# Expert products that read x from SBUF, and expert sums kept in PSUM for a whole stage

## The edit

The copy of the normalised x of the unit's tile into two PSUM banks is gone, and the product reads x from `xn` in SBUF. The two banks become a second pair of sums, so each of a stage's two tiles has its own pair. PE starts these sums with the tile's first head of a stage and goes on adding to them over all eight heads. DVE adds them to `h` once for each tile and stage instead of once for each unit. Semaphore counts follow; the attention of stage 0 uses the same banks under their new names.

```diff
-        acc = [ctx.enter_context(nc.psum_tensor(f"acc{c}", [P, BANK], F32)) for c in range(HALVES)]
-        x_cur = ctx.enter_context(nc.psum_tensor("x_cur", [P, D], F32))
+
+        acc = [[ctx.enter_context(nc.psum_tensor(f"acc{t}{c}", [P, BANK], F32)) for c in range(HALVES)] for t in range(NT)]
...
-                    act.wait_ge(acc_added, UNITS * s)
+                    act.wait_ge(acc_added, NT * s)
...
             def unit(n, k0, k1):
 
-                if k0 == 0:
-                    pe.wait_ge(acc_added, n)
+                s, j = divmod(n, UNITS)
+                t, first, last = n % NT, j < NT, j >= UNITS - NT
+                if k0 == 0 and first and s:
+                    pe.wait_ge(acc_added, NT * (s - 1) + t + 1)
...
-                        ins = pe.matmul(acc[c][g * GROUP_ROWS:(g + 1) * GROUP_ROWS, :], weight[:, octet_of(k), :],
-                                        v_ring[:, k % SLOTS, c * BANK:(c + 1) * BANK], start=(k < GROUPS),
-                                        stop=(k >= TOPK - GROUPS), skip_group_check=True)
+                        ins = pe.matmul(acc[t][c][g * GROUP_ROWS:(g + 1) * GROUP_ROWS, :], weight[:, octet_of(k), :],
+                                        v_ring[:, k % SLOTS, c * BANK:(c + 1) * BANK], start=(first and k < GROUPS),
+                                        stop=(last and k >= TOPK - GROUPS), skip_group_check=True)
...
             def products(n, k0, k1):
 
-                if k0 == 0:
-                    step = counted()
-                    step(dve.tensor_copy(x_cur[:], xn[:, tile_of(n), :]))
                 for k in range(k0, k1):
                     dve.wait_ge(u_landed[k % SLOTS], 16 * (2 * n + k // SLOTS + 1))
                     row = u_ring[:, k % SLOTS, :]
-                    dve.tensor_tensor_reduce(row, row, x_cur[:], 1.0, 0.0, ALU.mult, ALU.add,
+                    dve.tensor_tensor_reduce(row, row, xn[:, tile_of(n), :], 1.0, 0.0, ALU.mult, ALU.add,
                                              hid[:, n % 2, k:k + 1]).then_inc(u_slots_free, 1)
 
-            def add_unit(n):
+            def add_tile(n):
 
                 dve.wait_ge(v_slots_free, (n + 1) * TOPK + SLOTS)
                 for c in range(HALVES):
                     part = h[:, tile_of(n), c * BANK:(c + 1) * BANK]
-                    ins = dve.tensor_tensor(part, acc[c][:], part, ALU.add)
+                    ins = dve.tensor_tensor(part, acc[n % NT][c][:], part, ALU.add)
                 ins.then_inc(acc_added, 1)
...
-                if n >= 2:
-                    add_unit(n - 2)
+                if n >= UNITS and j < NT:
+                    add_tile(n - NT)
```

More of the change, by code:

```diff
@@ L216, in build @@
         v_sets = [v_tok, u_ring[:, 0, 2 * NS:3 * NS].rearrange("p (t c) -> p t c", c=P)]
-        o_banks = {0: x_cur[:, 0:NS], 1: o_part}
-        z_banks = {0: [z_own[:], acc[0][:]], 1: [z_own[:]] * 2}
-        t_banks = {0: [t_own[:], acc[1][:]], 1: [t_own[:]] * 2}
+        o_banks = {0: acc[1][0][:, 0:NS], 1: o_part}
+        z_banks = {0: [z_own[:], acc[0][0][:]], 1: [z_own[:]] * 2}
+        t_banks = {0: [t_own[:], acc[0][1][:]], 1: [t_own[:]] * 2}
         x_landed = [sem("x_landed0"), sem("x_landed1")]
@@ L409, in _ @@
                     for t in range(NT):
-                        sp.wait_ge(acc_added, n - NT + t)
+                        sp.wait_ge(acc_added, NT * (n // UNITS - 1) + t + 1)
                         sp.dma_start(out_tiles[t], h[:, t, :]).then_inc(out_stored, 16)
             for t in range(NT):
-                sp.wait_ge(acc_added, ALL_UNITS - NT + t + 1)
+                sp.wait_ge(acc_added, NT * (STAGES - 1) + t + 1)
                 sp.dma_start(out_tiles[NT + t], h[:, NT + t, :]).then_inc(out_stored, 16)
@@ L940, in first_pair @@
                     project_v0(0, i + 1, [1])
-                output(0, i, 0, [t_own[:], acc[1][:]])
+                output(0, i, 0, [t_own[:], acc[0][1][:]])
                 if more:
                     pe.wait_ge(proj_copied, i * PROJ + 2 * PROJ)
-                output(0, i, 1, [x_cur[:, BANK:D], vo_bank[:]])
+                output(0, i, 1, [acc[1][1][:], vo_bank[:]])
             project_q0(0, 0)
@@ L1276, in _ @@
                     stick0(0, i, u)
-                add_output(0, i, 0, [t_own[:], acc[1][:]])
-                add_output(0, i, 1, [x_cur[:, BANK:D], vo_bank[:]])
+                add_output(0, i, 0, [t_own[:], acc[0][1][:]])
+                add_output(0, i, 1, [acc[1][1][:], vo_bank[:]])
             norm(1, 0, 1, peer_gain_landed, 16)
@@ L1351, in _ @@
             coefficients(ALL_UNITS - 1)
-            add_unit(ALL_UNITS - 2)
-            add_unit(ALL_UNITS - 1)
+            add_tile(ALL_UNITS - 2)
+            add_tile(ALL_UNITS - 1)
 _INS = ['x', 'sb_norm', 'sb_w_qkv', 'sb_w_o', 'sw_norm', 'sw_w_qkv', 'sw_q_gain', 'sw_k_gain', 'sw_sinks', 'sw_w_o',
```

## What the kernel has to compute

```python
def peer(x, w_query, sub_keys, expert_u, expert_v):
    q = (xt @ w_query).reshape(T, PEER_HEADS, 2, PEER_HALF)
    sc = jnp.einsum('thpc,hpnc->thpn', q, sub_keys)
    ...                                   # top 16 of 128 x 128 pairs -> expert, gate = softmax
    def chunk(args):
        xc, ec, gc = args
        h = jnp.einsum('cd,chkd->chk', xc, expert_u[ec])
        coef = gc * jax.nn.gelu(h)
        return jnp.einsum('chk,chkd->cd', coef, expert_v[ec])
...
for i in range(DEPTH):
    h = h + attention_i(rmsnorm(h, ...))
    h = h + peer(rmsnorm(h, ffn_norm[i]), ...)
```

## Where the time went without the edit

| | before |
|---|---|
| time, median of 3 runs | 3208.03 us (3206.65 to 3210.51) |
| the profiled execution's own time | 3212.76 us |
| its span | 3210.9 us |
| busy: PE, DVE, ACT, POOL | 75%, 73%, 20%, 61% |
| granted PE clock, mean | 0.914 |
| DMA over the span | 1178.68 MB, mean 367 GB/s; the gathers' queue holds 86.2% of 16 engines' span |
| products, DVE | 1024, mean 1217 ns |
| gathers, POOL | 1024 of u, mean 947 ns; 1024 of v, mean 952 ns |

### Its profile

One profiled execution on the slowest core, in us unless ns is written; L12 is line 12 of the kernel. 1 busy time (PEld: TensorE's weight loads), 2 busy tenths in 40 slices (PEclk: granted clock), 3 DMA queues, 4 the chain that ended last, 5 costly groups with the idle time before them and its releaser, 6 DMA issues.

```text
span 3210.9 us, 30888 instructions
## 1 busy us (share of the span) xinstructions
PE 2407.8 (75%) x9176; PEld 1076.9 (34%) x9176; DVE 2332.6 (73%) x5657; ACT 641.2 (20%) x2154; POOL 1947.3 (61%) x2079
## 2 busy tenths in 40 slices
PE   8956878888777767766767767877677677777777
PEld 6733434435222423233322332333232222222211
DVE  2358878778777778778777777767787777777774
ACT  2221322222202212121221221212121111011110
POOL 0017666666667565656567656556667666666675
PEclk9968999999999888889899979888889999999999
DMA  5369999999999899999999999999999999999999
GB/s 154 105 197 393 384 399 390 397 397 395 393 406 406 320 366 375 392 337 368 373 393 407 396 327 387 364 372 331 387 379 406 407 406 406 406 406 404 384 408 361
DMA packets 411091, 1178.68 MB, mean 367 GB/s; under 512 B 36656, under 2 KB 139056, under 8 KB 410928
## 3 DMA queue, kind: packets, MB, share of 16 engines
q0 software_dynamic: 294912, 1073.87, 86.2%
q1 hardware_dynamic: 116016, 102.85, 10.3%
HBM read 1172.38 MB, written 4.19 MB: 366 GB/s over the span
## 4 chain that ended last, share of the span: by engine, by line
PE 33%; DMA 26%; DVE 22%; issue 9%; POOL 8%; ACT 2%; DVEq 0%; ACTq 0%; SPq 0%; POOLq 0%
DMA u_ring<-in_peer_u,expert 20%; PE acc L905 12%; DVE u_ring L1224 8%; PE qk_bank L722 7%; DMA v_ring<-in_peer_v,row_expert 6%; POOL v_ring L448 4%; POOL u_ring L448 4%; PE vo_bank L729 2%; DVE x_cur L1220 1%; PE vo_bank L851 1%; PE t_bank L840 1%; PE vo_bank L879 1%; DVE h L1232 1%; DVE top L1141 1%; PE z_bank L773 1%
## 5 line engine op out<-in xcount | busy, mean ns | idle before, releaser
L905 PE MATMUL acc<-v_ring,weight 128*32 128x512 f32 x4096 | 1433.1, 668 | 395.9 <-DMA v_ring<-in_peer_v,row_expert 326.8
L1224 DVE CUSTOM_DVE_ANT_0 u_ring<-u_ring,x_cur 128x1024 f32<-128x1024 f32 x1024 | 1225.0, 1217 | 440.9 <-DMA u_ring<-in_peer_u,expert 426.4
L448 POOL DMA_INDIRECT v_ring<-in_peer_v,row_expert x1024 | 974.4, 952 | 721.9 <-PE acc L905 461.2
L448 POOL DMA_INDIRECT u_ring<-in_peer_u,expert x1024 | 969.7, 947 | 528.4 <-issue 268.1
L905 PEld LDWEIGHTS acc<-v_ring,weight 128*32 128x32 f32 x4096 | 325.6, 117 | 1320.5 <-DMA v_ring<-in_peer_v,row_expert 709.5
L722 PE MATMUL qk_bank<-peer_xT,w_pq 128*128 128x256 f32 x1024 | 229.5, 383 | 0.7 <-ACT peer_xT L490 0.7
L621 ACT ACTIVATE weight<-row_mask,row_coef 128x32 f32<-128x32 f32 x1024 | 223.9, 306 | 2.1
L722 PEld LDWEIGHTS qk_bank<-peer_xT,w_pq 128*128 128x128 f32 x1024 | 194.4, 192 | 26.8 <-ACT peer_xT L490 1.1
L604 ACT ACTIVATE gelu_exp<-g 128x16 f32<-128x16 f32 x64 | 13.6, 212 | 941.6 <-DVE g L1241 941.5
L1232 DVE TENSOR_TENSOR h<-acc,h 128x512 f32<-128x512 f32 x128 | 82.2, 683 | 70.7 <-PE acc L905 70.7
L887 PE MATMUL t_bank<-octet_is,coef_rep 128*128 128x16 f32 x128 | 25.7, 277 | 123.4 <-DVE coef_rep L1256 123.4
(11 more groups left out here) (187 smaller groups left out, 2524.0 us busy)
## 6 DMA issues: line engine op xcount, KB each, us to landing
w_pq<-in_peer_w_query SPq DMA_DIRECT2D x32, 1024.0 KB, 16.5
u_ring<-in_peer_u,expert POOLq DMA_INDIRECT x1024, 12.8
v_ring<-in_peer_v,row_expert POOLq DMA_INDIRECT x1024, 12.8
w_queries<-in_sb_w_qkv SPq DMA_DIRECT2D x16, 512.0 KB, 8.3
w_k<-in_sb_w_qkv SPq DMA_DIRECT2D x16, 512.0 KB, 9.5
w_v<-in_sb_w_qkv SPq DMA_DIRECT2D x16, 512.0 KB, 8.1
wo<-in_sb_w_o SPq DMA_DIRECT2D x16, 512.0 KB, 5.7
w_queries<-in_sw_w_qkv SPq DMA_DIRECT2D x4, 2048.0 KB, 38.3
```

Source lines behind the costliest of these rows:

```text
L448: pool.indirect_dma_start(ring[:, slot, :], None, table.rearrange("l e d -> (l e) d"), bass.IndirectOffsetOnAxis(ap=rows, axis=0), element ...
L905: ins = pe.matmul(acc[c][g * GROUP_ROWS:(g + 1) * GROUP_ROWS, :], weight[:, octet_of(k), :], v_ring[:, k % SLOTS, c * BANK:(c + 1) * BANK] ...
L1224: dve.tensor_tensor_reduce(row, row, x_cur[:], 1.0, 0.0, ALU.mult, ALU.add, hid[:, n % 2, k:k + 1]).then_inc(u_slots_free, 1)
```

## A guess before measuring

The prediction took the DMA rings to bound the kernel outside the attention, and waits between PE, DVE and the rings beside it. Losses of 168 and 36 us, some 200 us, gave 3400 us, range 3290 to 3520.

## Timing with the edit

Slower: a run takes 0.84% more time than it did.

The changed kernel takes 3238.40 us, median of 5 runs (3229.82 to 3250.30); the kernel before takes 3210.51 us, median of 5 (3206.65 to 3216.14). The ratio is 1.0084, 95% interval 1.0061 to 1.0107: slower by some 28 us, 0.8%. The profiled execution of the changed kernel was the fastest of its five, 3229.82 us with a span of 3228.0 us, so the two traces differ by only 17 us.

A forecast was written before the change was run, and what follows sets the result against it.

The forecast's parts named there:

- a sum of some 200 us: Whole kernel: 168 us lost in 40 slots outside the attention plus 36 us in the 24 attention slots.
- the wait of a gather: GpSimd gathers: 42% chance of meeting a product, then waiting about half of it; 0.25 us each, 8 us a slot.
- the rule that each slot pays its own excess: Outside the attention: GpSimd needs 47.8 us a slot where 43.6 sufficed; 4.2 us times 40 slots, 168 us.
- the term for the attention slots: 24 attention slots: GpSimd idle time hides most of the wait; a net loss of 1.5 us each, 36 us.
- That gathers wait under products with two SBUF inputs: GpSimd gathers beside DVE products: a second SBUF input holds gathers up, as one of 1.91 us against 0.94 suggested.
- That packed products nearly double the wait: Where products run back to back: a gather just misses each gap and the loss nearly doubles; no separate size given.
- That the saved DVE work can help only the attention slots: DVE queue in 24 attention slots: copy and additions removed, 2.4 us a slot, shorten these by at most about 60 us.
- The strongest way to a faster time: Whole kernel: product fetches x without holding up gathers, shorter DVE queue advances attention slots; 3165 us, chance of faster 0.10.

## Looking back

### Why the forecast had the sign right and the size wrong

The main cause of the measured outcome: each product has two SBUF inputs now, and a GpSimd gather that begins while such a product runs stands still until the product ends. With the place of x as the only difference, and the copy and the additions left as they were, the kernel took 3296.0 us against 3211.5. Gathers went from 0.95 to 1.13 us on average there, and GpSimd's busy time rose by 370 us. The work that the change saves on DVE gives back 58 us of these 84, which leaves about the 28 us measured. With x in PSUM and the changed kernel's list of DVE work but for four copies (both tiles' sums in one pair of banks, the second tile's x left out) the kernel took 3197.1 us, 41 us below the changed one.

The forecast was 3400 us, range 3290 to 3520, from a sum of some 200 us; the kernel took 3238.4 us, 28 us more than before. The sign was right for the reason given, but it hung on a margin of some 28 us between a loss of 84 and a gain of 58. The steps that failed are the wait of a gather (0.25 us forecast, 0.16 measured), the rule that each slot pays its own excess, and the sign of the term for the attention slots. Point by point (a slot is the 32 gathers for one head of one tile; 24 of the 64 slots run beside attention):

- **That gathers wait under products with two SBUF inputs.** Right. The forecast took it from one gather of 1.91 us in the trace of before, beside two normalisation operations with two SBUF inputs. In the changed kernel 722 gathers began beneath a product and lasted 0.45 us longer, 327 of the 335 us that GpSimd's busy time rose. The page SBUF — State Buffer of the Trainium skill, section Who interferes with whom, says that such DVE instructions contend with GpSimd instructions that read SBUF; the trace agrees. The forecast had that one gather end just behind the change between the two operations. With each half of their 2.48 us, it ended some 0.85 us behind it, which is close to the 0.81 us at which the changed kernel's gathers end behind a product.
- **How long they wait: 0.25 us a gather, 8 us a slot of 32.** This term was mis-sized. The mean gather went from 0.950 to 1.113 us, 0.163 us or 5.2 us a slot. The forecast took a chance of 42% and a wait of half a product, 0.6 us; measured were some 36% and 0.45 us.
- **That packed products nearly double the wait, since a gather just misses each gap.** This did not come about. Only some 185 of 996 products followed the one before them directly. And where one did, the gap let the gather in: 132 gathers were held beneath a product with another right behind it, and each ended 0.80 to 0.82 us behind the end of the first. No product held up more than one gather.
- **That outside the attention the wait less a small reserve is all paid, 4.2 us a slot in 40 slots, 168 us.** With the measured wait the same sum is 39.7 + 5.2 - 43.6 = 1.3 us a slot, 52 us. From 2560 to 2880 us that is about what happened: 396 instead of 406 GB/s are 1.1 us on a slot of 43.6, and GpSimd's waits for PE to free a place of the v ring fell from 35.3 us, the longest 6.0, to 6.7 us, none over 0.3. What failed beyond the size is that slots were taken one by one, each paying its own excess. The 24 slots without attention in the first three stages took 71 us longer (1121 instead of 1050) and the last stage's 16 took 8 (722 instead of 714), but the attention slots took 59 less. With only every second product on SBUF, GpSimd had 217 us more work and the kernel took only 14 us longer; with all of them it had 370 us more and took 84 longer. In the changed kernel 318 of 335 us came out of GpSimd's waiting, mostly that for PE to free a place of the v ring (461 us before, 138 after).
- **That the attention slots lose 1.5 us each, net of the saved DVE work, 36 us.** Wrong in sign. From the first u gather of one slot to that of the next, the 24 attention slots took 1223 us before and 1164 after. This is not all gain by DVE's shorter queue: with the copy and additions kept and x read from SBUF the attention slots also fell, to 1194 us, while the 24 others rose to 1129 and the last stage to 746. The likely reading is that time is moved from one kind of slot to the other: a slower GpSimd stands less at a full ring beside the attention (65.1 us before and 25.6 after, from 1010 to 1350 us), and then has no lead to spend behind it. No run isolates this.
- **That the saved DVE work can help only the attention slots, by up to 60 us.** Half wrong. With x in PSUM, all of it was worth 14 us (3211.5 to 3197.1 us), of which the additions 9. With x in SBUF it was worth 58 us, of which the copy 49, and the last stage, without attention, gained 25 of them (746 to 722 us). With the copy gone, GpSimd's busy time was 53 us shorter and its unbusy time about the same: the gain came through fewer and shorter waits of gathers. How the copy's absence brings that about stays open.
- **The strongest way to a faster time: the product fetches x without holding up the gathers, 3165 us.** Its condition did not occur. Made to occur by x in PSUM (copied once a stage, both tiles' sums in one pair of banks), it gives 3197 us; the price named was too low by 32 us, again because the saved DVE work was valued too high.

### What to carry to other kernels

Before an operand of a frequent DVE operation moves from PSUM to SBUF, look in the timeline for a gather or another GpSimd instruction that begins beneath a DVE operation with two SBUF inputs. The copy into PSUM looked like 78 us of waste and kept 335 us of waits off GpSimd.

A cost on an engine with idle time is not paid by the sum of its waits: 217 us of more work on GpSimd cost 14 us, and 370 us cost 84. Nor is it free until the idle time of the whole kernel is used up: those 370 us stayed below the 443 that GpSimd had (span less busy time less what can't be used). Work out this reserve first, but by stretches. Where the waits are down to the usual gaps, the rest is paid, though another stretch still has idle time.

What saved work is worth depends on what paces the kernel at the time: the same copy and additions were worth 14 us in one version and 58 in the other.

### What the runs showed of the hardware that was not expected

- Only a gather that begins while the product already runs is held up. In the changed kernel's timeline a gather that begins 0.05 us ahead of a product lasts its 0.93 us though the product covers nearly all of it, and the product is not stretched either, 1.23 us:

```profile
2718.70 0.93 POOL L448 DMA_INDIRECT u_ring<-in_peer_u,expert  x1 [0.31 <-issue]
2718.75 1.23 DVE L1223 CUSTOM_DVE_ANT_0 u_ring<-u_ring,xn 128x1024 f32<-128x1024 f32 x1 [1.17 <-DMA u_ring<-in_peer_u,expert]
```

  In this trace 65 gathers begin less than 0.1 us ahead of a product, and none lasts over 0.97 us. The 701 that begin 0.10 to 1.09 us into a product all end 0.80 to 0.82 us behind its end. Why those just ahead of a product escape, though it runs 0.13 us behind their start, is not shown.

  The page SBUF — State Buffer of the Trainium skill, section Terms, says that DVE and GpSimd take the shared ports for a full instruction and that the loser fully blocks. The gathers held beneath a product agree, 0.81 us behind its end. Where the gather came first, this pair of instructions did not behave so: the product did not wait for the gather's end. The measurement decides.
- DVE itself pays almost nothing: its product takes 1223 ns with both inputs in SBUF and 1217 with x in PSUM, whereas the gathers became 17% longer.
- Waits of 0.16 us on average in 2048 gathers go with a shorter median time from issue to landing: 8.1 and 8.0 us against 12.8. That fewer gathers stand in the DMA queues at a time is the likely reason, not a shown one.
